# Attention scores of heads in two partition halves: from one group into one bank to two groups into two banks, matmuls in turns

### What does this kernel compute?

```python
# eA and, with a bias table, oA: q, k of 8 heads x 64; query blocks of 128
s = jnp.einsum('bqhd,bkhd->bhqk', q[:, qs:qe], k[:, :qe]) * scale
s = s + bias
p = jax.nn.softmax(jnp.where(mask, s, -jnp.inf), axis=-1)
outs.append(jnp.einsum('bhqk,bkhd->bqhd', p, v[:, :qe]))
# eB: 4 heads, two halves j of 64 each
s = jnp.einsum('bqhjd,bkhjd->bhjqk', q[:, qs:qe], k[:, :qe]) * scale
p = softmax(s);  p = p[:, :, 0] - lam * p[:, :, 1]
```

### What was edited?

A new function scores two items at once: it takes two banks, then issues a head of the first item and a head of the second in turns, and signals both items with the last matmul. In eA items 0 and 1, and 2 and 3, are scored so (4 and 5 stay single); in oA all three pairs. The matmuls of eB's two halves, which were issued one half after the other, are issued in turns too. In eA item 1 is scored a piece earlier than before, item 3 one slot earlier; in oA items 1, 3 and 5 are scored with 0, 2 and 4. VectorE's work on item 3 of eA is moved from piece 1 of `kv02` to piece 0, directly behind item 2. The second block, which uses `score`, is as before.

```diff
+    def score_two(a, i, ready):
+        t, _ = ITEMS[i]
+        nk = P * (t + 1)
+        b = [turn_bank(), turn_bank()]
+        for event in ready:
+            pe.wait_ge(*event)
+        for u in range(2):
+            K.place["s", a.name, i + u] = b[u]
+            free[b[u]] = (S.biased.at((a.name, i + u)),)
+        for k in range(len(ITEMS[i][1])):
+            for u in range(2):
+                h = ITEMS[i + u][1][k]
+                ins = T.matmul(banks[b[u]][:, k * nk:(k + 1) * nk], a.queries(h, t), a.keys(h, nk), start=True, stop=True)
+        ins.then_inc(*S.scored.done((a.name, i), (a.name, i + 1)))
...
         def diff_score(i):
             t, heads = DIFF_ITEMS[i]
             nk = P * (t + 1)
+            b = [turn_bank(), turn_bank()]
+            for event in b_ready:
+                pe.wait_ge(*event)
             for j in range(2):
-                b = turn_bank()
-                K.place["s", "eB", i, j] = b
-                for event in b_ready:
-                    pe.wait_ge(*event)
-                for k, h in enumerate(heads):
-                    ins = T.matmul(banks[b][:, k * nk:(k + 1) * nk], K.qT[64 * j:64 * j + 64, 4 + h, t * P:(t + 1) * P],
+                K.place["s", "eB", i, j] = b[j]
+                free[b[j]] = (S.biased.at(("eB", i, j)),)
+            for k, h in enumerate(heads):
+                for j in range(2):
+                    ins = T.matmul(banks[b[j]][:, k * nk:(k + 1) * nk], K.qT[64 * j:64 * j + 64, 4 + h, t * P:(t + 1) * P],
                                    K.kT[64 * j:64 * j + 64, 4 + h, 0:nk], start=True, stop=True)
-                ins.then_inc(*S.scored.done(("eB", i, j)))
-                free[b] = (S.biased.at(("eB", i, j)),)
+            ins.then_inc(*S.scored.done(("eB", i, 0), ("eB", i, 1)))
...
-        gemm("kv01", *headed("kv01"), None, {0: lambda: (prob_turn("eB", 2, 4), score_a(0)),
-                                             1: lambda: (diff_weigh(2), score_a(1)), 2: lambda: turn_a(0),
-                                             3: lambda: score_a(2)})
-        gemm("kv02", *copied("kv02"), None, {0: lambda: (weigh_a(0), turn_a(1), score_a(3)),
+        gemm("kv01", *headed("kv01"), None, {0: lambda: (prob_turn("eB", 2, 4), scores_a(0)),
+                                             1: lambda: diff_weigh(2), 2: lambda: turn_a(0), 3: lambda: scores_a(2)})
+        gemm("kv02", *copied("kv02"), None, {0: lambda: (weigh_a(0), turn_a(1)),
...
-        gemm("cc", *copied("cc"), None, {0: lambda: score_a(0), 2: lambda: turn_a(0), 3: lambda: (weigh_a(0), score_a(1))})
-        gemm("ch", S.conv.at(("u", 0)), S.conv.at(("u", 1)), None, {1: lambda: turn_a(1), 2: lambda: (weigh_a(1), score_a(2))})
-        gemm("cb", S.conv.at(("o", 0)), S.conv.at(("o", 1)), None, {0: lambda: turn_a(2), 1: lambda: (weigh_a(2), score_a(3)),
+        gemm("cc", *copied("cc"), None, {0: lambda: scores_a(0), 2: lambda: turn_a(0), 3: lambda: weigh_a(0)})
+        gemm("ch", S.conv.at(("u", 0)), S.conv.at(("u", 1)), None, {1: lambda: turn_a(1), 2: lambda: (weigh_a(1), scores_a(2))})
+        gemm("cb", S.conv.at(("o", 0)), S.conv.at(("o", 1)), None, {0: lambda: turn_a(2), 1: lambda: weigh_a(2),
                                                                     3: lambda: turn_a(3)})
-        gemm("kv11", *headed("kv11"), None, {0: lambda: (weigh_a(3), score_a(4)), 2: lambda: turn_a(4),
-                                             3: lambda: (weigh_a(4), score_a(5))})
+        gemm("kv11", *headed("kv11"), None, {0: lambda: (weigh_a(3), scores_a(4)), 2: lambda: turn_a(4),
+                                             3: lambda: weigh_a(4)})
...
         for p in pieces("kv02"):
             if p == 0:
                 item(2)
+                item(3)
                 head_sums("kv01", 2, 256)
             elif p == 1:
-                item(3)
                 head_rstd("kv01", 2, 256)
```

More of the change, by code:

```diff
@@ L757, in score_a, with scores_a @@
             score(a, i, q_ready)
+        def scores_a(i):
+            score_two(a, i, q_ready)
         def weigh_a(i):
@@ L852, in odd, with scores_a @@
         v_ready = list(copied("dv"))
-        def score_a(i):
-            score(a, i, q_ready)
+        def scores_a(i):
+            score_two(a, i, q_ready)
         def weigh_a(i):
```

### Where does the old version spend its time?

The page is one execution under the profiler, slowest core; times in us unless marked ns, Lnnn a source line. Parts: engine busy times, 40 slices in busy tenths (PEclk is TensorE's granted clock), DMA queues, the critical chain, the costliest instruction groups (busy, mean ns, idle before and its releaser), DMA issues.

```text
span 1670.3 us, 21349 instructions
## 1 busy us (share of the span) xinstructions
PE 1651.1 (99%) x8136; PEld 1375.8 (82%) x8136; DVE 1101.5 (66%) x1744; ACT 862.8 (52%) x1322; POOL 238.3 (14%) x343
## 2 busy tenths in 40 slices
PE   8999999999999999999999999999999999999997
PEld 6888887788888888888889888888898778888886
DVE  5776678866656556555776685555568887775555
ACT  5555457755555445444554555444444446454444
POOL 2499701000000000000000000000044442100000
PEclk9999999999999999999999999999999999999999
DMA  8666755444566565656644554566574444555552
GB/s 256 205 214 199 237 157 182 143 151 128 162 190 184 182 189 178 189 186 191 202 152 152 160 160 125 186 188 189 184 239 136 137 122 131 188 190 189 188 181 97
DMA packets 185249, 293.05 MB, mean 175 GB/s; under 512 B 13528, under 2 KB 106235, under 8 KB 184251
## 3 DMA queue, kind: packets, MB, share of 16 engines
q1 hardware_dynamic: 180288, 274.81, 53.3%
q0 software_dynamic: 4368, 16.29, 3.0%
q10 hardware_dynamic: 490, 0.59, 0.1%
HBM read 286.12 MB, written 5.25 MB: 174 GB/s over the span
## 4 chain that ended last, share of the span: by engine, by line
PE 92%; DVE 4%; ACT 3%; issue 1%; ACTq 0%; DVEq 0%
PE b L432 28%; PE b L434 27%; PE b L433 27%; PE b L590 2%; PE b L553 1%; DVE wlo L1563 1%; PE b L566 1%; PE b L496 1%; PE b L939 1%; ACT whi L1029 1%; PE b L800 1%; PE b L951 1%; PE b L816 1%; PE b L538 1%; PE b L512 1%
## 5 line engine op out<-in xcount | busy, mean ns | idle before, releaser
L1563 DVE TENSOR_TENSOR wlo<-raw,whi 128x1024 fp32r<-128x1024 f32 (+1 forms) x523 | 652.0, 1249 | 463.1 <-ACT whi L1029 462.3
L1029 ACT ACTIVATE whi<-raw 128x1024 fp32r<-128x1024 f32 (+1 forms) x523 | 550.1, 1053 | 578.8 <-PE b L434 576.7
L432 PE MATMUL b<-whi,hT 128*128 128x512 f32 (+1 forms) x1184 | 469.1, 396 | 2.0 <-DVE wlo L1563 2.0
L434 PE MATMUL b<-whi,hT 128*128 128x512 f32 (+1 forms) x1184 | 459.0, 388 | 0.0
L433 PE MATMUL b<-wlo,hT 128*128 128x512 f32 (+1 forms) x1184 | 458.3, 387 | 0.0
L432 PEld LDWEIGHTS b<-whi,hT 128*128 128x128 f32 x1184 | 222.9, 188 | 52.4 <-issue 7.1
L432 PE MATMUL b<-whi,oT 128*128 128x512 f32 x672 | 264.8, 394 | 0.0
L434 PE MATMUL b<-whi,oT 128*128 128x512 f32 x672 | 261.9, 390 | 0.0
L433 PE MATMUL b<-wlo,oT 128*128 128x512 f32 x672 | 261.5, 389 | 0.0
L434 PEld LDWEIGHTS b<-whi,hT 128*128 128x128 f32 x1184 | 222.8, 188 | 46.8
L433 PEld LDWEIGHTS b<-wlo,hT 128*128 128x128 f32 x1184 | 223.2, 188 | 42.6 <-issue 0.5
(11 more groups left out here) (315 smaller groups left out, 1780.3 us busy)
## 6 DMA issues: line engine op xcount, KB each, us to landing
raw<-in_ffn_w_in SPq DMA_DIRECT2D x350, 256.0 KB, 3.1
raw<-in_ffn_w_out SPq DMA_DIRECT2D x88, 512.0 KB, 3.3
raw<-in_w_ff SPq DMA_DIRECT2D x64, 512.0 KB, 3.8
raw<-in_w_in SPq DMA_DIRECT2D x40, 512.0 KB, 3.7
raw<-in_x_w_kv SPq DMA_DIRECT2D x32, 512.0 KB, 4.0
raw<-in_even_w_in SPq DMA_DIRECT2D x24, 512.0 KB, 4.3
raw<-in_odd_w_in SPq DMA_DIRECT2D x24, 512.0 KB, 3.8
raw<-in_x_w_q SPq DMA_DIRECT2D x16, 512.0 KB, 3.8
```

What stands on the lines that cost most here:

```text
L432: T.matmul(out, ah, bh, start=start, stop=False, skip_group_check=skip)
L434: return T.matmul(out, al, bh, start=False, stop=stop, skip_group_check=skip)
L1029: E.activation(K.whi[j % NSPLIT][:, 0:n], K.raw[j % NRAW][:, 0:n], ACT.Copy).then_inc(*S.whi.done(j))
L1563: V.tensor_tensor(K.wlo[j % NSPLIT][:, 0:n], K.raw[j % NRAW][:, 0:n], K.whi[j % NSPLIT][:, 0:n].bitcast(F32), ALU.subtract).then_inc(*S.wl ...
```

### How fast was the old version?

| | |
|---|---|
| time, median of 3 | 1671.17 us (1670.63 to 1671.47) |
| profiled execution | 1671.74 us, span 1670.3 us |
| PE busy | 1651.1 us, 99% |
| DVE busy | 1101.5 us, 66% |
| ACT busy | 862.8 us, 52% |
| granted TensorE clock, mean | 0.999 |
| HBM traffic | 174 GB/s over the span |

### What was expected?

TensorE was taken as the bound where the change acts. Pairs 5.3 us, first differential group at most 0.5 us, fewer changes 0.3 us: 6.1 us, less 0.6 us for waits, 5.5 us saved: 1665.7 us, within 1664.0 to 1669.2 us.

### Faster or slower?

The kernel needs nearly the same time, 0.25% less.

| | before | after |
|---|---|---|
| time, median of 18 runs | 1671.16 us (1670.09 to 1672.13) | 1666.85 us (1665.89 to 1670.4) |
| profiled execution | 1671.74 us, span 1670.3 us | 1666.33 us, span 1664.9 us |
| PE busy | 1651.1 us | 1643.7 us |
| DVE busy | 1101.5 us | 1102.8 us |

The ratio of after to before is 0.9975, with a 95% interval of 0.9968 to 0.9983: 4.3 us, or a quarter of a per cent, faster. The median lies inside the predicted range, 1.2 us above the predicted value.

The account below looks back on a forecast made before the run.

Parts of the forecast that it names:

- Two halves overlap even when issued one half after the other: Score groups: 256 columns of both halves last 1.14 us against 1.13 us; with 128 columns 1.64 us, full overlap about 1.1 us.
- Five pairs save 5.3 us: Two pairs in eA, three in oA: each costs about 1.1 us instead of 2.15 us, 5.3 us in all.
- fewer changes between small and large matmuls give 0.3 us: On TensorE: fewer switches between small and large matmuls save perhaps 0.3 us.
- The first differential group (eB's) gains at most 0.5 us: In eB: the first group gains at most 0.5 us; the other two overlap already and gain nothing.
- TensorE bounds the kernel where the change acts: Where scores are issued: large products waited only 2.0 us for split weights, so TensorE's score time lengthens the span directly.
- 0.6 us is enough for all waits: Deduction of 0.6 us from the saving, for waits and for weights that come no faster.
- later signals and two banks of three taken at once: At the pairs: a pair's first item signals later and two of three banks are taken together; counted against the saving.
- the distance of VectorE's work to the split weights: In eA: VectorE's earlier item 3, about 1.5 us, comes some ten us before its split weights are needed.
- The other way: Before each pair TensorE waits over 1.1 us for the second bank, about 1675 us; slower by over 0.2%: chance 0.05.
- The sum: Whole kernel: gains of 6.1 us less 0.6 us give 5.5 us saved, 1665.7 us.

### Why was the prediction right, and where its steps missed?

In this part eB is the differential attention and eA the forgetting attention, both in the first layer (the even mixer), and oA is the banded attention of the second layer (the odd mixer). A pair is two items whose scores are now issued together, of even and of odd heads, which lie in the two halves of the partitions; in turns means a head of the one and a head of the other, one after the other. The eB, eA and oA stretches are the parts of TensorE's timeline around each, measured between the same instructions in every kernel.

**The cause of the gain.** The time fell by 4.3 us, from 1671.16 to 1666.85 us, because TensorE runs 64-row matmuls of the two partition halves beside each other, so that two items together cost what one did. In the profiled executions five groups of about 1.1 us were saved, and about 2 us of the gain in the even mixer came back as waits for VectorE. With the pairs of the second 128 queries made of heads of the same half, all else equal, a pair of 256 columns lasted 1.99 us instead of 1.13 us and the kernel took 1668.12 us. The Trainium skill, page "TensorE: Matmul & The Clock Gate", section "Part 3: Packing small matmuls — row/col tiling", says that matmuls in different tiles of the array run concurrently, that a weight load overlaps matmuls in flight only if its row group differs, and that matmuls keep their order. The traces agree with the first: eight records in 1.13 us against 1.99 us. No run here took the other two apart; the changed kernel relies on the last, as it signals both items of a pair with the last matmul alone.

**Two halves overlap even when issued one half after the other, with 128 columns only in part.** Right, and read from eB before the change: with the turns undone but the pairs kept, groups of 256 columns stayed at 1.14 us, those of 128 columns went from 1.16 to 1.71 us, and the kernel took 1666.9 us. Most of the gain is the pairing. The turns are worth 0.55 us for each group of 128 columns; of the three such groups, oA's reached the end of its stretch in full (61.58 against 62.14 us), eA's not at all, and eB's in part at most.

**Five pairs save 5.3 us, and fewer changes between small and large matmuls give 0.3 us.** The size of a pair was right. In oA three pairs shortened their stretch from 65.16 to 61.58 us, 3.58 us: three groups of 1.09 and 1.06 us and 0.4 us of gaps around them. With oA's pairs alone the kernel took 1668.13 us. The gaps were underestimated: they came to 0.12 us a pair, where 0.3 us for five pairs is 0.06 us. Most of it stood ahead of a group: from the product with the values to a score group 0.93 us passed (878.26 to 879.19 us before), to a large product only 0.81 us (876.46 to 877.27 us after). The Trainium skill, page "TensorEngine Tiling (Array Packing)", section "Tiling Modes", states that a change of tiling mode drains TensorE; these pauses at the edges of a group are in line with that, though no run took them apart.

**The first differential group (eB's) gains at most 0.5 us.** The group itself fell by 0.55 us (1.71 to 1.16 us). The sum counted the whole 0.5 us, and less came. In the profiled execution TensorE waited at the next transposition of probabilities for VectorE's blend, 0.69 us instead of 0.19 us, and the whole eB stretch took 41.49 us against 41.45 us before. That wait differs between executions: with the same eB code it was 0 to 0.69 us in five traces, and the stretch was 41.10 us in the mean, against 41.41 us in three traces without the turns. So by the means eB gave about 0.3 us, from few traces, and how much it gives seems to hang on when the blend is ready. VectorE waits for ScalarE ahead of that work, 1.40 us in both kernels, and at the same distance from the start of the stretch (17.80 and 17.84 us), so a shorter score did not bring it forward.

**TensorE bounds the kernel where the change acts, and 0.6 us is enough for all waits.** This is the step that missed most. It holds in the odd mixer, where nothing was given back. In the even mixer TensorE was ahead of VectorE by almost nothing: the change brought eA's instructions forward by 2.5 us up to the weighing of item 1 (322.46 less 319.13 us, with 0.8 us of the shift there at the start), and at eB's second output transposition 1.75 us of waiting stood where 0.21 us had been. Of 2.5 us there remained 1.0 us. That VectorE now sets the eA stretch is shown by its length, which was 45.41 us in the changed kernel, 45.46 us with a group of 128 columns 0.55 us longer, and 45.41 us with a pair 0.86 us longer, while the wait shrank from 1.75 us to 1.16 and 0.86 us. It is shown by VectorE's timeline too. From 306.86 to 333.7 us VectorE waits for nothing in the changed kernel; in the same work of the kernel before it waited once, 0.93 us for ScalarE, and 0.93 us is nearly all of the 1.0 us by which the stretch got shorter. The prediction did name later signals and two banks of three taken at once, but priced them from no row; it looked at the distance of VectorE's work to the split weights (10 us, harmless: those waits stayed at 0.8 us) and not at its distance to the small banks, which turn in threes.

**The other way: TensorE stands still before each pair for its second bank, 1675 us.** This did not happen: on TensorE's timeline no wait stands before any of the five pairs. A bank did come free too late, but it was that of an output transposition, once, and by 1.5 us more than before.

**The sum.** 5.5 us were forecast and 4.3 us measured. By the traces it was 3.6 us in oA and 1.0 to 1.3 us in the even mixer, where the forecast had 3.2 us and 2.3 us. The waits took about 2.0 us instead of 0.6 us, 1.4 us more than forecast, and larger gaps gave back only some 0.3 us. The time lies in the range because the range reached far enough, not because the waits were known.

**Two attempts to win the 1.5 us back failed.** With the low part of eB's first group written earlier the kernel took 1667.76 us, and with the row factors of `kv01` later 1667.94 us: each time the old wait vanished and one of 2.51 or 1.81 us stood at a later bank, as VectorE's work ahead of it had stayed, and the clock fell behind it. The move of item 3's bias, in contrast, is a needed part of the change: with it undone TensorE waited 2.37 us and the kernel took 1669.75 us, 2.9 us more than the changed one. By the trace 1.7 us of this is the clock, which fell behind the wait (an estimate from its shares), and 0.6 us VectorE's order itself. That less work on VectorE would give the 1.5 us back was not tried.

### What carries over to other kernels?

Score matmuls of 64 rows cost half if neighbours in the queue come from different partition halves. Every such pair here also went to two different banks, and one bank for both was not tried. It is enough to put them back to back; turns matter only for the groups of 128 columns. Before counting such a gain, look for the stretch's second engine: how long it idles there bounds what can be saved (here VectorE 0.93 us, and 1.0 us was saved). Moving that engine's work helped once, ahead of the banks that TensorE needed first, and twice it only moved the wait. Keep every new wait on TensorE short, as its clock may fall behind it.

### What did the runs show of the hardware?

A single short wait inside dense work can cost more than itself. Behind waits of 2.51, 2.37 and 1.81 us the granted clock fell to 0.50 (1.2 GHz instead of 2.4 GHz) in a stretch of 2 us, and lay between that and 1.00 in the ones beside it; matmuls of 512 columns were then 0.43 us apart instead of 0.23 us. Each time the shares that the clock lacked add up to 1.7 us. In the third case TensorE had been idle for hardly longer than in the changed kernel's profile, whose wait of 1.75 us left the clock at 1.00. The stretch with 1.81 us of waiting took 1.7 us more. The page "TensorE: Matmul & The Clock Gate" of the Trainium skill, section "Why this matters for your kernels", advises against idle gaps of TensorE between bursts of matmuls beyond a certain length, to avoid a drop of the clock. The traces agree that one gap can bring the drop, and here 1.81 us was enough once, while 1.75 us in another profile was not.

The executions of the changed kernel that were not looked into by stretches had mean clocks of 0.996 to 0.999, and the slowest, 1670.4 us, had 0.996. With the turns undone, where the wait is 1.16 us, none of 8 runs was above 1667.57 us; of the changed kernel's 18 runs two were. It fits that the wait of 1.75 us lowers the clock in some executions and not in others, and that this hides the 0.5 us of the turns in the medians. It is not shown: two runs are few, and no trace of such an execution was taken.
